# A hybrid attention block on eight cores: norm scales folded into the split of the weights, and the first transfers in order of use

## What was changed

It takes the multiplications by `g_mix` and `g_mem` off the token tiles. The split of every weight piece that needs one takes the scale along instead: ScalarE as `scale` of the copy, VectorE as the scalar of (landed x scale) - hi. A piece of 128x1024 that holds several groups of 128 input channels has one scale per group, so its split is made of 4 operations of 256 columns (`swakv`) or 2 of 512 (`memk`, `memv`). For the unsplit queries, GpSimd multiplies `x_whole` by the scale in a second pass. The turn of the doubled queries `J_QF` moves from beside the piece ("qm", 0) to ("qm", 1). ScalarE's queue issues one token quarter and the second part of the first weights (it had four token quarters); SyncE's queue issues the scales, the first weights' first part, the other block's first quarter, and then the later quarters after pieces 1, 3 and 5.

```diff
-    ("qm", 0): [("raw", J_QA), SPLIT, ("turn", "job", J_QF)],
-    ("qm", 1): [SPLIT],
+    ("qm", 0): [("raw", J_QA), SPLIT],
+    ("qm", 1): [("turn", "job", J_QF), SPLIT],
...
-    ("gate", 1, 4): [SPLIT, ("prev_gain",)],
+    ("gate", 1, 4): [SPLIT],
...
-    ("gate", 2, 2): [SPLIT, ("x_prev",), ("mem_gain", 0)],
-    ("gate", 2, 3): [("gather", 7), ("out", 7), ("dup", J_QM), SPLIT, ("mem_gain", 1)],
+    ("gate", 2, 2): [SPLIT, ("x_prev",)],
+    ("gate", 2, 3): [("gather", 7), ("out", 7), ("dup", J_QM), SPLIT],
...
-        def up_gain(n):
-            at = G_MLP + PIECES[n][2]
-            return vecs[:, at:at + 1]
+        def scaled_parts(n, first=0):
+
+            kind, *a = PIECES[n]
+            at, parts = {"kv": (G_MIX + a[0], 1), "gate": (G_MIX + a[-1], 1), "swakv": (G_MIX + 4 * a[0], 4), "memk": (G_MEM + 2 * a[0], 2),
+                         "memv": (G_MEM + 2 * a[0], 2), "up": (G_MLP + a[-1], 1)}.get(kind, (None, 1))
+            wide = width(n) // parts
+            return [(slice(i * wide if i else first, (i + 1) * wide), None if at is None else vecs[:, at + i:at + i + 1]) for i in range(parts)]
...
# SyncE: the first transfers
-                for cut in (W_FIRST, slice(W_FIRST.stop, KV_W)):
-                    src, dst = (half[:, :, cut] for half in (weights_source(0), w(0, slice(0, KV_W))[2].rearrange("p (k n) -> p k n", k=1)))
-                    sp.dma_start(dst, src).then_inc(w_landed[LANDED_AT[0]] if cut.start else w_first_landed, 16)
+                src, dst = first_weights(W_FIRST)
+                sp.dma_start(dst, src).then_inc(w_first_landed, 16)
+                load_first(0, (1,))
                 for n in range(1, SLOTS):
-                    if n in (2, 4):
-                        load_first(1 + n // 2)
                     load_piece(n)
+                    if n in (1, 3, 5):
+                        load_first(1 + n // 2, range(2))
...
# GpSimd
                         gp.tensor_tensor(x_whole, xt_own.hi.bitcast(F32), xt_own.lo.bitcast(F32), ALU.add).then_inc(x_whole_done, 1)
+                        pool.wait_ge(x_whole_done, 1)
+                        gp.tensor_tensor(x_whole, x_whole, gain(G_MIX, KD, P), ALU.mult).then_inc(x_whole_done, 1)
...
-                    elif what == "mem_gain":
-                        half, = a
-                        ks = slice(4 * half, 4 * half + 4)
-                        pool.wait_ge(mem_landed, 16)
-                        gp.tensor_tensor(mem_t.landed[:, ks], mem_t.landed[:, ks], gain(G_MEM + 4 * half, 4, M), ALU.mult).then_inc(c_gained, 1)
...
# ScalarE: its first transfers
-                for part in range(2):
-                    for j in range(2):
-                        ks = X_PART[part]
-                        nc.scalar.dma_start(xt(j).landed[:, ks], io["x_feat"][j][:, ks]).then_inc(xt_first[j][part], 16)
+                nc.scalar.dma_start(xt(0).landed[:, X_PART[0]], io["x_feat"][0][:, X_PART[0]]).then_inc(xt_first[0][0], 16)
+                src, dst = first_weights(slice(W_FIRST.stop, KV_W))
+                nc.scalar.dma_start(dst, src).then_inc(w_landed[LANDED_AT[0]], 16)
...
# ScalarE and VectorE: the split of a piece
-                        if PIECES[n][0] == "up":
-                            copy(hi, landed, scale=up_gain(n)).then_inc(w_hi_done, 1)
-                        else:
-                            copy(hi, landed).then_inc(w_hi_done, 1)
+                        for cut, scale in scaled_parts(n, 0 if n else W_FIRST.stop):
+                            hi, _, landed = w(n, cut)
+                            last = copy(hi, landed, **({} if scale is None else {"scale": scale}))
+                        last.then_inc(w_hi_done, 1)
...
# VectorE: a token block
-                        if tuple(a) not in POOL_GAINS:
-                            tt(part_of[2], part_of[2], gain(G_MIX, ks.stop, P), ALU.mult).then_inc(x_gained, 1)
...
-                        lo_of(lo, landed, up_gain(n) if PIECES[n][0] == "up" else None, hi).then_inc(w_lo_done, 1)
+                        for cut, scale in scaled_parts(n, 0 if n else W_FIRST.stop):
+                            hi, lo, landed = w(n, cut)
+                            last = lo_of(lo, landed, scale, hi)
+                        last.then_inc(w_lo_done, 1)
```

More of the change, by code:

```diff
@@ L485, in block_program @@
         CONSTS = 7
-        WHOLE_STEPS = 1
+        WHOLE_STEPS = 2
         vecs_landed, small_landed, late_landed, mask_landed = sem("vecs_landed"), sem("small_landed"), sem("late_landed"), sem("mask_landed")
@@ L496, in block_program @@
         x_whole_done = sem("x_whole_done")
-        x_gained, x_gained_pool, x_hi, x_lo, x_squared, x_stat = (sem(f"x_{k}") for k in ("gained", "gained_pool", "hi", "lo", "squared", "stat"))
+        x_hi, x_lo, x_squared, x_stat = (sem(f"x_{k}") for k in ("hi", "lo", "squared", "stat"))
         w_landed = [sem(f"w_landed{i}") for i in range(PLACES + len(ROOMS))]
@@ L512, in block_program @@
         prev_landed, mem_landed, bias_landed, bias_ready = sem("prev_landed"), sem("mem_landed"), sem("bias_landed"), sem("bias_ready")
-        c_gained, c_hi, c_lo = sem("c_gained"), sem("c_hi"), sem("c_lo")
+        c_hi, c_lo = sem("c_hi"), sem("c_lo")
         swav_hi, swav_lo, memv_hi, memv_lo = sem("swav_hi"), sem("swav_lo"), sem("memv_hi"), sem("memv_lo")
@@ L545, in xt @@
             return xt_own if j == 0 else xt_slot[(j - 1) % 2]
-        POOL_GAINS = [(j, part) for part in range(4) for j in range(2)][1:]
         X_PART = [slice(k, k + 2) for k in range(0, KD, 2)]
@@ L636, in weights_source, with first_weights @@
             return rows("w_mlp_down", a[0] * KD + a[1], 1, 0, D)
+        def first_weights(cut):
+            return [half[:, :, cut] for half in (weights_source(0), w(0, slice(0, KV_W))[2].rearrange("p (k n) -> p k n", k=1))]
         def width(n):
@@ L927, in load_rows, with load_first @@
                     sp.dma_start(row_slot[(r - 1) % 2], src).then_inc(rows_landed[1 + (r - 1) % 2], 16)
-                def load_first(part):
-                    for j in range(2):
+                def load_first(part, blocks):
+                    for j in blocks:
                         ks = X_PART[part]
@@ L1149, in fox_values @@
                         copy(fox_v[:, j, 4 * i:4 * i + 4, 0:HD], bank.rearrange("p (h d) -> p h d", d=HD), scale=rstd[:, j:j + 1]).then_inc(v_hi, 1)
-                for part in range(2):
-                    for j in range(2):
-                        ks = X_PART[part]
-                        nc.scalar.dma_start(xt(j).landed[:, ks], io["x_feat"][j][:, ks]).then_inc(xt_first[j][part], 16)
+                nc.scalar.dma_start(xt(0).landed[:, X_PART[0]], io["x_feat"][0][:, X_PART[0]]).then_inc(xt_first[0][0], 16)
+                src, dst = first_weights(slice(W_FIRST.stop, KV_W))
+                nc.scalar.dma_start(dst, src).then_inc(w_landed[LANDED_AT[0]], 16)
                 act.wait_ge(consts_made, 4)
                 copy(warm[:], minus_half[:, 0:1])
-                act.wait_ge(vecs_landed, 16)
                 for what, *a in TIMELINE:
@@ L1160, in _ @@
                         ks, count = x_part(*a)
-                        if tuple(a) in POOL_GAINS:
-                            act.wait_ge(x_gained_pool, POOL_GAINS.index(tuple(a)) + 1)
+                        if a[0] < 2:
+                            act.wait_ge(xt_first[a[0]][a[1]], 16)
                         else:
-                            act.wait_ge(x_gained, max(count - len(POOL_GAINS), 1))
+                            act.wait_ge(xt_landed[(a[0] - 1) % 2], 16 * (a[0] // 2))
                         if a[0] >= 3:
@@ L1178, in _ @@
                             hi, _, landed = w(0, W_FIRST)
+                            act.wait_ge(vecs_landed, 16)
                             act.wait_ge(w_first_landed, 16)
-                            copy(hi, landed).then_inc(w_first_hi, 1)
-                        hi, _, landed = w(n, slice(0 if n else W_FIRST.stop, width(n)))
+                            copy(hi, landed, scale=vecs[:, G_MIX:G_MIX + 1]).then_inc(w_first_hi, 1)
                         act.wait_ge(w_landed[LANDED_AT[n]], 16 * fills(n))
@@ L1327, in _ @@
                         half, = a
-                        act.wait_ge(c_gained, half + 2)
+                        act.wait_ge(mem_landed, 16)
                         copy(mem_t.hi[:, 4 * half:4 * half + 4], mem_t.landed[:, 4 * half:4 * half + 4]).then_inc(c_hi, 1)
                     elif what == "x_prev":
-                        act.wait_ge(c_gained, 1)
+                        act.wait_ge(prev_landed, 16)
                         copy(xt_prev.hi, xt_prev.landed).then_inc(c_hi, 1)
@@ L1403, in _ @@
                             dve.wait_ge(w_first_hi, 1)
-                            tt(lo, landed, hi.bitcast(F32), ALU.subtract).then_inc(w_first_lo, 1)
-                        hi, lo, landed = w(n, slice(0 if n else W_FIRST.stop, width(n)))
```

(6 more changed lines are left out.)

## The computation

```python
D_MODEL, SEQ, N_MEM, BLOCK, D_FF, EPS = 1024, 1024, 256, 128, 4096, 1e-6

def rmsnorm(x, g):
    y = x * lax.rsqrt(jnp.mean(x * x, axis=-1, keepdims=True) + EPS)
    return y * g

h = rmsnorm(x, g_mix)                      # g_mix: one scale per input channel
proj = h @ w_in                            # 1024 -> 5896 columns
qa, ka, va, qf, kf, vf, fl, qm, gl = jnp.split(proj, SPLIT_POINTS, axis=-1)
ya = swa_attention(norm(qa), norm(ka), va, sinks, rel_bias) @ w_o_swa   # window of 128
yf = forgetting_attention(norm(qf), norm(kf), vf, log_sigmoid(fl + b_forget)) @ w_o_fox
mk, mv = jnp.split(rmsnorm(mem, g_mem) @ w_mem_kv, 2, axis=-1)          # 256 memory tokens
ym = memory_attention(norm(qm), norm(mk), mv) @ w_o_mem
gates = sigmoid(gl + b_gate)               # 3 x 1024 columns
x = x + (gates[0] * ya + gates[1] * yf + gates[2] * ym) @ w_out
x = x + square(relu(rmsnorm(x, g_mlp) @ w_mlp_up)) @ w_mlp_down
```

## Where the time went without the edit

| | |
|---|---|
| median of three runs | 377.27 us (376.45 to 387.84) |
| profiled execution | 377.56 us; span of its slowest core 375.8 us |
| TensorE matmul | 356.5 us busy (95%) |
| VectorE | 296.9 us (79%); in 180 to 230 us 44.3 of 50 |
| ScalarE | 245.3 us (65%); in 200 to 210 us 9.9 of 10 |
| GpSimd | 72.6 us (19%) |
| DMA busy share | 0.90 to 1.00 in 180 to 230 us, 0.29 in 230 to 240 us |
| VectorE, gain on a token block 128x1024 (L1392) | median 1222 ns, 6 times |
| VectorE, w_lo 128x1024 (L1360) without and (L1361) with a scale | mean 1247 and 1279 ns |
| ScalarE, w_hi 128x1024 without and with a scale | mean 1050 and 1146 ns |
| VectorE, dup 128x512 at 115.01 us, GpSimd idle | 0.69 us |
| a 128x256 operation on VectorE, on ScalarE | 0.41 us, 0.40 us |

### Its profile

The page is one execution under the profiler, slowest core; times in us unless marked ns, Lnnn a source line. Parts: engine busy times, 40 slices in busy tenths (PEclk is TensorE's granted clock), DMA queues, the critical chain, the costliest instruction groups (busy, mean ns, idle before and its releaser), DMA issues.

```text
span 375.8 us, 5265 instructions; the slowest of 8 cores (372.7 to 375.8 us)
## 1 busy us (share of the span) xinstructions
PE 356.5 (95%) x1896; PEld 301.4 (80%) x1896; DVE 296.9 (79%) x386; ACT 245.3 (65%) x359; POOL 72.6 (19%) x85
## 2 busy tenths in 40 slices
PE   5899999999999999999988999899999999999995
PEld 5798989999985468888868788787777888888873
DVE  1666564565567998799889986998989999997892
ACT  2557464364537468597669885863859989776780
POOL 2414243685342400003052202000001000000000
PEclk9899999999999999999999999999999999999999
DMA  7991341566899999897898995599999999999921
GB/s 122 289 312 72 116 154 43 182 212 167 250 274 274 296 282 260 230 325 205 236 338 290 205 293 149 159 295 334 266 323 328 291 326 308 311 324 327 341 98 57
DMA packets 32998, 90.78 MB, mean 242 GB/s; under 512 B 3587, under 2 KB 6828, under 8 KB 32716
## 3 DMA queue, kind: packets, MB, share of 16 engines
q1 hardware_dynamic: 30428, 85.20, 74.8%
q10 hardware_dynamic: 2544, 5.24, 5.3%
HBM read 87.80 MB, written 2.11 MB: 239 GB/s over the span
## 4 chain that ended last, share of the span: by engine, by line
PE 46%; DVE 21%; DMA 12%; POOL 6%; issue 5%; ACT 5%; SPq 3%; ACTq 0%; POOLq 0%; DVEq 0%
PE psum L648 12%; PE psum L649 12%; PE psum L650 12%; DVE w_lo L1360 6%; DMA w_landed<-in_w_mlp_down 5%; DMA xt_slot_landed<-in_x_feat 5%; PE psum L882 4%; PE psum L744 3%; POOL head_rstd L1065 2%; DVE dup L1454 2%; DMA row_slot<-in_x_rows 2%; ACT w_hi L1144 1%; POOL decay L1094 1%; POOL head_rstd L1063 1%; PE psum L713 1%
## 5 line engine op out<-in xcount | busy, mean ns | idle before, releaser
L1360 DVE TENSOR_TENSOR w_lo<-w_landed,w_hi 128x1024 fp32r<-128x1024 f32 (+2 forms) x94 | 114.7, 1247 | 11.4 <-ACT w_hi L1144 11.0
L1144 ACT ACTIVATE w_hi<-w_landed 128x1024 fp32r<-128x1024 f32 (+2 forms) x95 | 96.4, 1050 | 17.4 <-DMA w_landed<-in_w_in 9.1
L648 PE MATMUL psum<-w_hi,xt_slot_hi 128*128 128x384 f32 x168 | 55.2, 328 | 1.3 <-DVE xt_slot_lo L1398 0.9
L650 PE MATMUL psum<-w_hi,xt_slot_lo 128*128 128x384 f32 x168 | 54.2, 323 | 0.0
L649 PE MATMUL psum<-w_lo,xt_slot_hi 128*128 128x384 f32 x168 | 54.2, 323 | 0.0
L1361 DVE SCALAR_TENSOR_TENSOR w_lo<-w_landed,vecs,w_hi 128x1024 fp32r<-128x1024 f32 x32 | 39.4, 1279 | 3.6 <-ACT w_hi L1144 3.5
L1144 ACT ACTIVATE w_hi<-w_landed,vecs 128x1024 fp32r<-128x1024 f32 x32 | 34.9, 1146 | 4.7 <-DMA w_landed<-in_w_mlp_up 2.8
L1063 POOL TENSOR_SCALAR head_rstd<-head_ssq 128x8 f32<-128x8 f32 (+1 forms) x13 | 10.1, 779 | 127.9 <-DVE head_ssq L1441 127.8
L648 PE MATMUL psum<-w_hi,xt_own_hi 128*128 128x512 f32 (+3 forms) x80 | 30.5, 381 | 4.2 <-DVE w_lo L1404 2.1
L648 PEld LDWEIGHTS psum<-w_hi,xt_slot_hi 128*128 128x128 f32 x168 | 32.0, 190 | 2.1 <-DVE xt_slot_lo L1398 1.1
L649 PEld LDWEIGHTS psum<-w_lo,xt_slot_hi 128*128 128x128 f32 x168 | 32.0, 191 | 0.0
(11 more groups left out here) (251 smaller groups left out, 761.2 us busy)
## 6 DMA issues: line engine op xcount, KB each, us to landing
w_landed<-in_w_in SPq DMA_DIRECT2D x38, 512.0 KB, 7.0
w_landed<-in_w_mlp_up SPq DMA_DIRECT2D x32, 512.0 KB, 20.4
w_landed<-in_w_mlp_down SPq DMA_DIRECT2D x32, 512.0 KB, 20.2
w_landed<-in_w_mem_kv SPq DMA_DIRECT2D x8, 512.0 KB, 11.5
w_landed<-in_w_out SPq DMA_DIRECT2D x8, 512.0 KB, 12.4
w_landed<-in_w_in SPq DMA_DIRECT2D x7, 516.0 KB, 12.1
row_slot<-in_x_rows SPq DMA_DIRECT2D x7, 512.0 KB, 7.4
xt_slot_landed<-in_x_feat SPq DMA_DIRECT2D x6, 512.0 KB, 5.3
```

Source lines behind the costliest of these rows:

```text
L648: mm(out, a_hi, b_hi, start=first, stop=False)
L650: return mm(out, a_lo, b_hi, start=False, stop=last)
L1144: copy = lambda out, src, **scale: nc.scalar.activation(out, src, ACT.Copy, **scale)
L1360: return tt(out, psum_part, hi.bitcast(F32), ALU.subtract)
```

## Expected

TensorE, busy for 356.5 of 375.8 us, was the bound, so only its idle time could be won. Terms of 1.0 + 0.9 + 0.6 + 2.0 = 4.5 us gave 377.3 - 4.5 = 372.8 us, range 370.2 to 375.8.

## On the chip

The edit saved 0.86% of the run time.

The changed kernel takes 373.7 us (median of 4 runs, 373.15 to 373.97) beside 377.12 us: a ratio of 0.9914, 95% interval 0.9895 to 0.9933, so 3.2 us less (2.5 to 4.0). Ratios compare the fast executions alone, while a median counts all of them, now and then a slow one too. The profiled execution took 373.44 us, with a span of 371.7 us on its slowest core (before: 375.8 us).

What follows compares the result with a forecast made beforehand.

Steps and rivals of the forecast that it cites:

- 1.0 us for the start: Kernel start: ScalarE's 1.28 us wait for the first weights' second part shrinks, as it lands about 1 us sooner; about 1.0 us.
- 0.6 us for the doubled queries: Queries: moving the turn one piece later removes TensorE's 0.8 us wait, less some 0.2 us if GpSimd's second pass is late.
- The wait of 0.9 us for a token block (block 3) in the keys' stage goes: Keys' stage: a 1.22 us VectorE gain leaves each block's chain, so TensorE's 0.9 us wait for a low half goes.
- GpSimd's late scalings cost VectorE 3.2 us, and 2.0 of TensorE's 3.5 us come back: Gates' end: without GpSimd's memory-token scaling, dup and two w_lo shorten; 2.0 us counted of TensorE's 2.2 and 1.3 us waits.
- VectorE works 0.45 us more for each K/V piece, 0.3 us for each memory piece, 0.06 us for each gate piece: Costs set against the gates' end gain: two K/V and eight memory pieces 3.3 us on VectorE, partly there, plus 24 gate pieces.
- An earlier TensorE frees places earlier and the gain reaches the end: Transfers pause for space around 230 to 240 us (share 0.29), so the gain should reach the end.
- The other side: Gates' end: narrow and dearer splits cost some 5 us more than freed GpSimd returns; start's gain lost to slow clock; 378.5 us.

## Afterwards

### Why the prediction was nearly right, and which terms were not

The main cause of the 3.2 us is that the token scalings left GpSimd and VectorE. With the first transfers put back as they were, the changed kernel took 375.33 us beside 377.41, a ratio of 0.994: the fold alone is worth 2.3 us. By stages, in the median of the cores, the change gains 1.2 us in the keys and values, 1.4 us between the gates and the memory attention, and 1.0 us after TensorE's last product. The new order of the transfers alone, in the kernel before, took 377.8 us, a ratio of 1.0001 (0.9985 to 1.0018). I forecast 372.8 us within 370.2 to 375.8; 373.7 us was measured. The way and the main mechanism, the GpSimd scalings that hold up VectorE at the gates' end, were right. The sum of 4.5 us was 1.3 us too large: two of its terms, 1.0 us for the start and 0.6 us for the doubled queries, together show no more than 0.6 us in the stages, and the forecast came that near only because 1.0 us that the prediction doesn't name came at the end. That part is luck.

- **The first weights' second part lands 1 us sooner, worth about 1.0 us.** It landed sooner as said: in the median of the eight cores its high half is ready at 8.5 instead of 9.9 us. The gain did not last: TensorE reaches the product with the bucket table at 31.5 against 32.1 us in the median, and this figure differs by up to 1.4 us between profiles of one and the same start. ScalarE begins to split the last of the eight first weight pieces at 26.0 us in the median, and before at 25.3. The bytes ahead of it are what they were: here the order of use helped the first piece and not the last. What the order adds to the fold, 1.0 us by the two ratios (0.994 and 0.9914), has intervals that overlap, and stays open.
- **The wait of 0.9 us for a token block (block 3) in the keys' stage goes.** It went, and the stage of the keys gave 1.2 us (76.5 to 75.3), 1.6 us with the fold alone. The chain from block 2's tokens to block 3's loses two VectorE operations of 1.2 us, and it was this chain that ended the early lead of the kernel with the new order alone.
- **The wait of 0.8 us for the doubled queries goes with the turn moved, 0.6 us net.** This step failed. The wait went, and 0.7 us of waiting for the first softmax (probs) came right behind it: from the first query product to the first product with the values it is 33.2 us before and 33.3 us in every kernel with the moved turn. By the rows, TensorE had done its gate products at about 136.9 us and stood until the exponential was done: a reduction (1.2 us), the exponential (1.1 us) and the turn follow the scores at their own length. No run changed the turn alone. I took a wait away at one place without asking what the next place waits for. The second pass of GpSimd over x_whole cost nothing there: it ended at 107.4 us, and the queries started at 107.6 right behind the product before them.
- **GpSimd's late scalings cost VectorE 3.2 us, and 2.0 of TensorE's 3.5 us come back.** The mechanism was right and both sizes were off: the change gave 1.4 us there in the median core, and GpSimd's scalings had cost more than 3.5. With those three multiplications taken out of the kernel before and nothing put in their place, it took 374.25 us beside 377.22, and the stage from the gates to the memory attention fell from 94.6 to 90.5 us: 4.1 us, of which 2.5 us show in the time of the slowest core. The changed kernel has 93.2 us there, so it gives 2.7 us of the 4.1 back.
- **VectorE works 0.45 us more for each K/V piece, 0.3 us for each memory piece, 0.06 us for each gate piece.** For the K/V pieces that was VectorE's true price (eight operations of 256 columns took 3.25 us, two of 1024 columns 2.35), for the memory pieces it was 0.2 us (two of 512 columns took 1.42, one of 1024 1.21), but I let most of it be hidden. It is not: at the gates' end VectorE works without a pause, and everything put there delays the biased gates that TensorE waits for. With the memory pieces whole and unscaled the stage takes 92.3 us (0.9 less), with the K/V pieces whole too 90.9 us (1.4 less again, and the wait of 1.2 us for gates is gone on seven of eight cores). These medians also hold what late weights cost some cores; by the quickest core of each kernel the steps are 92.4, 91.7, 90.8 and, in the kernel before without the three multiplications, 90.4 us. The last step would fit the scale on the gate pieces, which no run took off alone. ScalarE carries the same widths and is busy for 9.96 and 9.69 us of the two stretches of 10 us from 200 us on.
- **What I left out:** the time won ran into a transfer. On four of the eight cores ScalarE waits 1.2 to 3.0 us for the first memory weights where it waited for GpSimd before. Those cores took 93.4 to 95.1 us for the stage from the gates to the memory attention, in the order of their waits, and the other four 92.4 to 93.0: the core that waited longest was the slowest of all. With the window bias's transfer of 1024 KB issued later this wait went on seven of the eight cores and the stage took 92.4 instead of 93.2 us in the median; the overall time (373.42 us) could not be told apart.
- **What nobody counted:** the end. From TensorE's last product to the end of the span it took 4.4 us before and 3.4 us after. It is the wait for the last output transfer, 2.9 us on the slowest core before and 1.7 after, and it is short in all five kernels with folded scales and long in all three that multiply token tiles. The prediction has no term for it, and its cause stays open.
- **An earlier TensorE frees places earlier and the gain reaches the end.** Right: from the first output projection to TensorE's last product it is 132.3 us in every kernel, in the median of its cores.
- **The other side** I named, that the narrow splits outweigh the freed GpSimd, lost: 2.7 us, the late weights among them, against 4.1. The slow-clock stretch that was part of it did not appear: in the profiled execution after the change every core was granted 0.998 or more in the mean.

On the contention, the rows first: in the kernel before dup, VectorE's scaling of the doubled memory queries, starts at 195.12 us, 0.06 us after GpSimd's multiplication, and takes 2.38 us, while the same operation takes 0.69 us in each kernel whose GpSimd is idle then. The Trainium skill, page SBUF — State Buffer, section "Who interferes with whom", says that a VectorE instruction with two inputs in SBUF contends with a GpSimd instruction that reads SBUF, and that the one which starts later is blocked rather than slowed. The trace agrees roughly: GpSimd's two multiplications took 4.19 us, so the first ended at about 197.2 us, and dup at 197.50. Had dup been blocked until then and run for its 0.69 us afterwards, it would have ended at about 197.9.

On the narrow splits: four scaled operations of 256 columns cost VectorE 0.45 us more than one unscaled of 1024, and 0.4 us more than a scaled one (2.47 us for two). The Trainium skill, page VectorE: DVE Perf Modes, section on the TRN2 errata, says that each SBUF operation pays a fixed cost, once for a large tile and again for each small one. The rows agree in kind, 3.25 against 2.47 us for the same 2048 columns with their scale.

### What to carry to other kernels

Work moved off a side engine can be worth more than its own time on the path, because it also frees the engine that it blocked; measure that by leaving it out before building its replacement. The replacement must then be costed in the same stretch: where an engine works without a pause, an added half microsecond is not hidden, so look twice at a scale that varies along the columns if it cuts the split into narrow operations there. And a wait that ends a stage early only counts if the next wait on that engine does not grow by the same amount: follow the chain to the next milestone before adding the term. Last, compare all cores and not one slowest core with another: the first weights seemed 2.8 us sooner that way, and were 1.4 us sooner in the median.

### What was unexpected in the hardware

The delay also goes the other way and hits the smallest operations. GpSimd's root chain for the memory queries has one operation on 128x4 values; beside VectorE's w_lo and xt_prev_lo (188.41 to 190.82 us) it took 2.30 us, and 0.20 us later on (changed kernel, timeline of GpSimd):

```profile
188.58 2.30 POOL L1069 TENSOR_SCALAR head_rstd<-head_ssq 128x4 f32<-128x4 f32 x1 [17.93 <-DVE head_ssq L1429]
...
208.14 0.20 POOL L1069 TENSOR_SCALAR head_rstd<-head_ssq 128x4 f32<-128x4 f32 x1 [16.17 <-DVE head_ssq L1429]
```

The change leaves this one in place, and it stands in front of TensorE's remaining wait of 0.9 us for dup (the doubled memory queries).

A lower clock can be free. Before the change four of the eight cores (here core 3) ran part of the stretch behind TensorE's wait of 2.2 us for dup at half clock, granted 0.83 to 0.90 in the mean; core 2 stayed at 1.00:

```profile
190.00:200.00 10.00, 7.79 (x34) 6.40 (x33) 9.02 (x7) 6.31 (x8) 7.14 (x4) 0.83 0.96 277
```

```profile
190.00:200.00 10.00, 7.79 (x40) 6.03 (x38) 9.01 (x9) 6.33 (x7) 7.40 (x4) 1.00 1.00 325
```

Core 3 then waited 0.3 us for gates and core 2 waited 1.3 us, and both took 94.6 us for the stage: the slow products only filled a wait that VectorE would have ended anyway. After the change, with that wait at 0.9 us, every core was granted 1.00 in the same stretch.
